# Row products on GpSimd and ScalarE, one block of four of an inversion on GpSimd, and projection tiles in other stages

## The edit

The 32 row products are made on GpSimd, in place in the buffer of the loaded row, and summed on ScalarE; that buffer has two rows for three. The four input tiles of the pooling are projected at the end of the projection stage, into a tile that outlives it, while six of the gate tiles (the first gate of channel tiles 0 to 5) move from the inversion to the pooling stage. In the inversion GpSimd solves the last of the four blocks and VectorE the other three, with a wait at the end of each half; the gate tiles left there are ordered anew, and none stands ahead of the first half's turned matrices.

```diff
+UORDER = (3, 2, 1, 0)
+UPAD = max(WINDOWS) // 2
+EARLY_A = 6
...
-    NM, MR = 4 * KT, 3
+    NM, MR = 4 * KT, 2
     ORDER = (1, 0, 2)
     NT = 3 + 3 * NPAIR
+    NU = len(WINDOWS)
+    u_c = g["u_c"]
...
+                    src = g["wz_in"][UORDER[n - NT]] if n >= NT else g["wlora_in"] if j is None else g["wpair_in"][j]
+                    q = 0 if n >= NT else i if j is None else ORDER[i]
...
+                pool.wait_ge(s_si, 1)
+                for m in range(NM):
+                    pool.wait_ge(s_wt[m % MR], 16 * (m // MR) + 16)
+                    pool.tensor_tensor(wt[:, m % MR, :], wt[:, m % MR, :], silu[:, :], ALU.mult).then_inc(s_rp, 1)
+                pool.memset(u_c[:, :, :, :], 0.0).then_inc(s_uz, 1)
...
+                def dot(m):
+                    act.wait_ge(s_rp, m + 1)
+                    act.activation(wt[:, m % MR, :], wt[:, m % MR, :], ACT.Copy, scale=0.5, accum_out=mc[:, m:m + 1]).then_inc(s_dot, 1)
...
+                def taken(i):
+                    n = NT + i
+                    act.wait_ge(s_z, n + 1)
+                    act.activation(u_c[:, i, :, UPAD:UPAD + GRID_W], segs(n)[0][1][:, :].rearrange("p (r c) -> p r c", c=GRID_W),
+                                   ACT.Copy).then_inc(s_uc, 1)
...
                     squared(j)
+                    dot(4 * j)
                     decays(j)
+                    dot(4 * j + 1)
                     scaled(3 * j + 4)
                     high(3 * j + 6)
+                    dot(4 * j + 2)
                     gate(j)
                     rnorm(j)
                     if j:
                     high(3 * j + 7)
                     rates(j)
                     turned(j)
+                    dot(4 * j + 3)
...
+                high(NT + 2)
+                act.wait_ge(s_uz, 1)
+                for i in range(NU):
+                    taken(i)
+                    if i == 0:
+                        high(NT + 3)
...
-                def dot(m):
-                    if m >= NM:
-                        return
-                    dve.wait_ge(s_wt[m % MR], 16 * (m // MR) + 16)
-                    if m:
-                        dve.wait_ge(s_dot, m)
-                    dve.scalar_tensor_tensor(cond[:, :], wt[:, m % MR, :], 0.5, silu[:, :], ALU.mult, ALU.mult,
-                                             accum_out=mc[:, m:m + 1]).then_inc(s_dot, 1)
...
-                    dot(4 * j)
                     if j:
                         unit(j - 1)
                         keys(j - 1)
                         queries(j - 1)
-                    dot(4 * j + 1)
                     if j < NPAIR:
                         summed(j)
                         shift(3 * j + 4)
                         low(3 * j + 6)
                         bounded(j)
-                    dot(4 * j + 2)
+                    if j == NPAIR:
+                        low(NT + 2)
                     if j:
                         bonus(j - 1)
                         keys_out(j - 1)
+                    if j == NPAIR:
+                        low(NT + 3)
                     if j < NPAIR:
                         shift(3 * j + 5)
                         low(3 * j + 7)
-                    dot(4 * j + 3)
...
+                product(NT)
+                product(NT + 1)
                 pe.wait_ge(s_at, 4 * NPAIR)
                 bonus(NPAIR - 1)
+                product(NT + 2)
+                product(NT + 3)
...
+                low(0)
+                low(1)
                 pooled(0)
-                low(NW - 1)
+                low(2)
                 for j in range(4):
                     out_low(j)
                 for i in range(1, NW):
                     pooled(i)
                     pooled_low(i - 1)
+                    low(i + 2)
...
+                def gate(j):
+                    pe.wait_ge(s_lo, j + 1)
+                    if j >= 2:
+                        pe.wait_ge(s_gk, j - 1)
+                    for k in range(KT):
+                        mm = split_mm(pe, bank[j % 2][:, :], wzh[:, j % 2, k, :], wzl[:, j % 2, k, :], hx_hi[:, k, :], hx_lo[:, k, :],
+                                      k == 0, k == KT - 1)
+                    mm.then_inc(s_gp, 1)
...
+                gate(0)
+                gate(1)
                 for i in range(NW):
                     pool_product(i)
                     if i:
                         pe.wait_ge(s_plo, i)
                         for j in range(4):
                             yb(j, i - 1)
+                    gate(i + 2)
...
-    NZ = 4 * NPAIR
+    TILES = [(j, 1) for j in range(EARLY_A)] + [(j, i) for j in range(EARLY_A, NPAIR) for i in range(2)]
+    TURN = [sum(i == TILES[t][1] for _, i in TILES[:t]) for t in range(len(TILES))]
+    NZ = 2 * len(TILES)
     KH = KT // 2
+    KD = 3
...
+                steps = Chain(pool, s_pc)
+                for b in range(2):
+                    pool.wait_ge(s_gz, b + 1)
+                    pool.wait_ge(s_ric, 16 * b + 16)
+                    for u in range(HB - 1):
+                        n, w = u + 1, HB - 1 - u
+                        o = gm[:, KD, 0:n * w].rearrange("u (s t) -> u s t", s=n)
+                        steps(pool.tensor_tensor(o, gz[:, KD, 0:n, u:u + 1].broadcast_to((NU, n, w)),
+                                                 gt[b][:, KD, u:u + 1, n:HB].broadcast_to((NU, n, w)), ALU.mult))
+                        steps(pool.tensor_tensor(gz[:, KD, 0:n, n:HB], gz[:, KD, 0:n, n:HB], o, ALU.add))
+                    pool.sem_inc(s_pinv, 1)
...
-                high(0)
-                high(1)
                 act.wait_ge(s_hb, 1)
                 for i in range(NG):
                     products(0, i)
-                    gate(i)
+                high(0)
+                high(1)
                 for n in range(16):
                     turned_in(0, n)
                 for i in range(NG):
                     products(1, i)
-                    gate(4 + 2 * i)
-                    gate(5 + 2 * i)
+                    gate(2 * i)
+                    gate(2 * i + 1)
                 for n in range(16):
                     turned_in(1, n)
                     if n % 4 == 3:
-                        gate(12 + n // 4)
-                gate(16)
+                        gate(8 + n // 4)
+                gate(12)
+                gate(13)
                 turned_out(0)
-                gate(17)
-                gate(18)
+                gate(14)
+                gate(15)
                 for r in range(6):
                     inner(0, r)
                     if r % 2:
-                        gate(19 + r // 2)
+                        gate(16 + r // 2)
                 for r in range(6):
                     corner(0, r)
-                    if r % 2:
-                        gate(22 + r // 2)
-                for m in range(25, NZ):
-                    gate(m)
+                    if r == 1:
+                        gate(19)
...
                 for b in range(2):
                     if b:
                         dve.wait_ge(s_gy, b)
                         dve.wait_ge(s_rx, 8 * b)
                         ch(dve.tensor_copy(gz[:, :, :, :], eye[:, :, :].unsqueeze(1).broadcast_to((NU, 4, HB, HB))))
+                        dve.sem_inc(s_gz, 1)
                     dve.wait_ge(s_ric, 16 * b + 16)
                     for u in range(HB - 1):
                         n, w = u + 1, HB - 1 - u
-                        o = gm[:, :, 0:n * w].rearrange("u k (s t) -> u k s t", s=n)
-                        ch(dve.tensor_tensor(o, gz[:, :, 0:n, u:u + 1].broadcast_to((NU, 4, n, w)),
-                                             gt[b][:, :, u:u + 1, n:HB].broadcast_to((NU, 4, n, w)), ALU.mult))
-                        ch(dve.tensor_tensor(gz[:, :, 0:n, n:HB], gz[:, :, 0:n, n:HB], o, ALU.add))
-                        if u % 2 and m0 < (17, NZ)[b]:
+                        o = gm[:, 0:KD, 0:n * w].rearrange("u k (s t) -> u k s t", s=n)
+                        ch(dve.tensor_tensor(o, gz[:, 0:KD, 0:n, u:u + 1].broadcast_to((NU, KD, n, w)),
+                                             gt[b][:, 0:KD, u:u + 1, n:HB].broadcast_to((NU, KD, n, w)), ALU.mult))
+                        ch(dve.tensor_tensor(gz[:, 0:KD, 0:n, n:HB], gz[:, 0:KD, 0:n, n:HB], o, ALU.add))
+                        if u % 2 and u > 1 and m0 < (14, NZ)[b]:
                             low(m0)
-                            if m0 % 4 == 3:
-                                gated((m0 - 7) // 4)
+                            if m0 >= 5 and m0 % 2 and TILES[(m0 - 5) // 2][1] == 1:
+                                gated((m0 - 5) // 2)
                             m0 += 1
+                    dve.wait_ge(s_pinv, b + 1)
                     dve.sem_inc(s_inv, 1)

```

More of the change, by code:

```diff
@@ L133, in build @@
             hx_lo = sb(mid, "hx_lo", [P, KT, SEQ], F32R)
[L134 to L141, removed]
+            with ExitStack() as pooling:
```

(148 more changed lines are left out.)

84 lines of the change are left out of this document (42 added, 42 removed).

## The computation

```python
def ada_split(cond, w_mod, b_mod):
    m = jax.nn.silu(cond) @ w_mod + b_mod
    return jnp.split(m, 6, axis=-1)
...
def rwkv_step(S, inp):
    r, w, k, v, a, b = inp
    sa = jnp.einsum('bdhvk,bdhk->bdhv', S, a)
    S = S * w[..., None, :] + sa[..., None] * b[..., None, :] + v[..., None] * k[..., None, :]
    return S, jnp.einsum('bdhvk,bdhk->bdhv', S, r)
...
def pool_branch(u, mean_fn, w_pool, pool_scale, w_b_out):
    outs = [jnp.einsum('btc,cd->btd', mean_fn(u[..., j * POOL_GROUP:(j + 1) * POOL_GROUP], win), w_pool[j])
            for j, win in enumerate(POOL_WINDOWS)]
    return (jnp.concatenate(outs, axis=-1) * pool_scale) @ w_b_out

def merge_branches(z, ya, mean_fn, b_gate, w_pool, pool_scale, w_b_out, w_o):
    yb = pool_branch(z[..., SHIFT_COLS:SHIFT_COLS + D_B], mean_fn, w_pool, pool_scale, w_b_out)
    gates = jax.nn.sigmoid(z[..., SHIFT_COLS + D_B:] + b_gate)
    m = gates[..., :D_MODEL] * ya + gates[..., D_MODEL:] * yb
    return m @ w_o
```

## Baseline

| | us |
|---|---|
| median of three runs | 2539.57 (2539.25 to 2540.54) |
| the profiled execution's own time | 2535.24 |
| its span | 2533.4 |
| busy: TensorE matmuls | 2013.9 (79%) |
| busy: VectorE | 1661.4 (66%) |
| busy: ScalarE | 853.6 (34%) |
| busy: GpSimd | 680.0 (27%) |

### One profiled run, no edit

One profiled execution on the slowest core, in us unless ns is written; L12 is line 12 of the kernel. 1 busy time (PEld: TensorE's weight loads), 2 busy tenths in 40 slices (PEclk: granted clock), 3 DMA queues, 4 the chain that ended last, 5 costly groups with the idle time before them and its releaser, 6 DMA issues.

```text
span 2533.4 us, 40846 instructions
## 1 busy us (share of the span) xinstructions
PE 2013.9 (79%) x16281; PEld 1230.6 (49%) x16281; DVE 1661.4 (66%) x3506; ACT 853.6 (34%) x1682; POOL 680.0 (27%) x577
## 2 busy tenths in 40 slices
PE   5999947888678788887899887777777777778877
PEld 3766635666667776575455432333333333333332
DVE  4699964687034344554776777777777777777764
ACT  4666633465434343223223222222222121212121
POOL 0000020000112121002344445444444444444441
PEclk8999978988689999898999999999989999988999
DMA  6477653523443231436999999999999999999995
GB/s 240 155 254 250 224 204 143 186 72 117 176 166 140 104 137 45 169 117 242 421 420 415 383 420 416 420 421 419 421 419 421 420 421 419 421 420 421 421 421 214
DMA packets 136029, 742.01 MB, mean 293 GB/s; under 512 B 17920, under 2 KB 25120, under 8 KB 69280
## 3 DMA queue, kind: packets, MB, share of 16 engines
q0 software_dynamic: 73728, 536.90, 51.1%
q1 hardware_dynamic: 60960, 200.41, 21.8%
q10 hardware_dynamic: 1152, 2.10, 0.2%
HBM read 683.67 MB, written 55.69 MB: 292 GB/s over the span
## 4 chain that ended last, share of the span: by engine, by line
DMA 30%; PE 15%; DVE 4%; issue 3%; ACT 2%; POOL 0%; DVEq 0%; ACTq 0%
DMA uv<-in_uv_in,ic 30%; PE bank L2654 13%; DVE junk L2539 2%; DMA scores_dram<-later 1%; PE bank L92 1%; PE bank L94 1%; PE bank L93 1%; ACT dg L2451 1%; PE bank L2635 1%; POOL uv L2374 0%; DVE wql L2503 0%; ACT ge L2446 0%; ACT L2446 0%; DVE gc_ L2544 0%; ACT L2291 0%
## 5 line engine op out<-in xcount | busy, mean ns | idle before, releaser
L2654 PE MATMUL bank<-uv,dg 128*128 128x512 f32 x1664 | 816.1, 648 | 212.2 <-ACT dg L2451 212.1
L2654 PEld LDWEIGHTS bank<-uv,dg 128*128 128x128 f32 x1664 | 335.4, 206 | 682.8 <-issue 404.3
L2374 POOL DMA_INDIRECT uv<-in_uv_in,ic x416 | 478.2, 1150 | 627.8 <-PE bank L2654 556.5
L2539 DVE SCALAR_TENSOR_TENSOR junk<-uv,gr 128x1024 f32<-128x1024 f32 x416 | 510.1, 1226 | 185.7 <-DMA uv<-in_uv_in,ic 158.1
L2446 ACT ACTIVATE ge<-dt_ 128x4 f32<-128x4 f32 (+1 forms) x130 | 26.7, 205 | 945.1 <-DVE junk L2539 945.0
L2654 PE MATMUL bank<-uvx,dg 128*128 128x512 f32 x384 | 185.7, 641 | 52.5 <-ACT dg L2451 52.5
L2451 ACT ACTIVATE dg<-ident,gc_ 128x128 f32<-128x128 f32 x512 | 163.9, 390 | 31.2 <-DVE gc_ L2544 29.1
L2539 DVE SCALAR_TENSOR_TENSOR junk<-uvx,gr 128x1024 f32<-128x1024 f32 x96 | 117.7, 1226 | 58.6 <-DMA uvx<-in_uv_in,ic 56.0
L2654 PEld LDWEIGHTS bank<-uvx,dg 128*128 128x128 f32 x384 | 76.4, 204 | 161.7 <-issue 90.1
L2374 POOL DMA_INDIRECT uvx<-in_uv_in,ic x96 | 114.5, 1193 | 120.8 <-PE bank L2654 110.4
L92 PE MATMUL bank<-hx_hi,wzh 128*128 128x512 f32 x160 | 70.5, 440 | 34.9 <-DVE wzl L984 19.4
(11 more groups left out here) (362 smaller groups left out, 3704.7 us busy)
## 6 DMA issues: line engine op xcount, KB each, us to landing
pair_record<-rec SPq DMA_DIRECT2D x32, 768.0 KB, 4.9
wt<-in_wrow_in SPq DMA_DIRECT2D x32, 512.0 KB, 4.4
wraw<-in_wpair_in SPq DMA_DIRECT2D x24, 512.0 KB, 3.6
xb<-pair_record SPq DMA_DIRECT2D x16, 768.0 KB, 6.2
wm<-in_wmod SPq DMA_DIRECT2D x4, 2048.0 KB, 20.9
wz<-in_wz_in SPq DMA_DIRECT2D x32, 256.0 KB, 3.3
wraw<-in_wq_in SPq DMA_DIRECT2D x16, 512.0 KB, 6.4
uv<-in_uv_in,ic POOLq DMA_INDIRECT x416, 28.1
```

The costliest lines, as they stand in the source:

```text
L2374: pool.indirect_dma_start(ring(i), None, g["uv_in"], bass.IndirectOffsetOnAxis(ap=ic[:, s % ICR, k:k + 1], axis=0)).then_inc(su[row_slot[i ...
L2539: dve.scalar_tensor_tensor(junk[:, :], ring(i)[:, 0:D], 1.0, hc[:, t % 2, :], ALU.mult, ALU.mult, accum_out=dt[:, k:k + 1]).then_inc(s_ud, 1)
L2654: mm = pe.matmul(acc(t, c)[:, :], dg[:, n % 2, k, :], ring(i)[:, D + 512 * c:D + 512 * c + 512], start=h == 0 and q == 0 and k == 0, stop= ...
```

## Measured

Run time went up by 0.8%.

The changed kernel takes 2559.73 us (median of seven runs, 2551.03 to 2564.41) for 2539.25 before in the same comparison: a ratio of 1.008, 95% interval 1.0063 to 1.0096, some 20 us slower.

What follows compares the result with a forecast made beforehand. Stages run one after another, so each one's gain or loss reaches the end; with VectorE and GpSimd taking turns, 0 + 3 + 5 - 39 + 42 = +11 us gave 2551 us, range 2498 to 2578.

Steps and rivals of the forecast that it cites:

- take turns: Projection and inversion: VectorE operations with two SBUF inputs and GpSimd operations exclude each other; total +11 us, chance about two in three.
- the two readings: Whole kernel: engines side by side, -43 us (about 2497 us), or VectorE and GpSimd taking turns, +11 us.
- priced at +3 us: Projection under turns: 0 for the row products, +3 us for four input tiles and two more weight splits at its end.
- the offloaded products come out even: Projection: GpSimd's row products, 1.84 us each, are longer than those removed, so under turns the stage gains nothing, 0 us.
- the sum: Three stages under turns: projection 0 + 3, pooling + 5, inversion - 39 + 42, together +11 us.
- the 12 us that the prediction gave the offload: Projection, engines side by side: 39 us of row products leave VectorE, TensorE's share leaves about 12 us to gain.
- the four input tiles at the stage's end: Projection's end: takes the four input tiles and two more weight splits, +3 us.
- Pooling was priced right: Pooling: six tiles for four, about 11 us more for a TensorE that idled 15 of 65, estimated +5 us.
- 39 us gained: Inversion: three blocks of four save about 22 us, twelve weight splits leaving some 8, an earlier start 9.
- 42 taken back by turns: Inversion: GpSimd's 10,912 elements in each half at 1.8 ns, 39 us for both halves, 42 with overheads.
- 9 were forecast: Inversion's start: without gate tiles ahead of it, it saves 9 us.
- the forecast of 1.84 us for the row product: Projection: each row product on GpSimd takes 1.84 us, longer than the 1.219 us product removed from VectorE.

## Looking back

### Why the prediction was right about the outcome, and which of its terms were wrong

It forecast 2551 us, slower by 11, on the ground that VectorE operations with two SBUF inputs and GpSimd operations would take turns; it gave this two chances in three. The kernel took 2559.73 us, slower by about 20. The mechanism was right, for GpSimd operations that read SBUF; the total came as near as it did partly by luck, as two errors in the inversion cancelled, and the range, 2498 to 2578, was wide enough for almost any course between the two readings.

**The main cause is the turn-taking, and it was measured.** With GpSimd's reads of SBUF taken away (zero fills in place of its products and steps, the rest of the kernel unchanged) one run took 2509.5 us, some 50 less than the changed kernel and 29 less than before. VectorE's three-block steps fell from 0.882 and 0.859 us to 0.705 and 0.708, its weight splits from 1.897 to 1.216 us, its scans from 2.678 to 1.745. That the fills are also shorter is not the reason: splits that ran through fills still took 1.22 us. Nor is the granted clock: in the inversion it was 0.73 in the changed kernel and 0.76 with fills, in the projection 0.96 and 0.99. In the projection VectorE gave up 32 products worth 39.0 us, with 2.7 us of accumulator reads, and GpSimd's reads lengthened its other operations by 40.1 us (274.8 us busy with them, 234.7 without): it got back next to nothing. Operations that read PSUM and one SBUF tile did not grow: the shift of 511 elements took 0.745 us on average in the changed kernel and 0.746 before, and one that ran from 340.87 us, wholly inside a GpSimd product (339.28 us, 3.11 long), took 0.75.

The Trainium skill, "SBUF — State Buffer", section "Who interferes with whom", says that a VectorE instruction with two SBUF inputs contends with a GpSimd instruction that reads SBUF, and not with one that only writes it. The traces agree on both sides: 1.897 us for a split in a kernel with GpSimd reads, 1.216 with fills alone. The same page, section "SBUF: two separate sides", has the loser wait for the whole instruction of the other. The traces agree, but for the last 0.13 to 0.14 us of the operation: the split at 325.86 us, undisturbed 1.216 long, ended 1.08 us after the product that it met, and an inversion step of 0.76 us ended 0.62 us after the short GpSimd operation that it met. What a turn costs VectorE is what is left of GpSimd's operation when VectorE comes upon it: 2.2 us for that split, which came 0.09 us behind the product's start, and 0.33 us for that step, which came in the middle of an operation.

**The projection was priced at +3 us and lost 18.4.** Two terms were wrong. First, I let the offloaded products come out even. With them put back on VectorE the stage took 313.4 us instead of 325.3, so the offload cost 11.8; between the two kernels with the inversion's blocks back on VectorE it was 8.2 (322.1 and 313.9), so 8 to 12 us is what the runs bear. Turn-taking by itself only cancels VectorE's relief: VectorE was busy 274.8 us with the products on GpSimd and 271.9 with them back. The rest is VectorE's waiting, some 9 us more, in good part for ScalarE, which the sum had left out: against the kernel with all work back on VectorE, VectorE waited 6.4 us more ahead of the third tile's shift (9.8 for 3.4) and 3.3 more ahead of a scan, but 2.8 less ahead of other shifts, and TensorE waited 10.5 more (23.5 for 13.0) for ScalarE's decay values. ScalarE has 40.6 us of sums more in its order and waited 12.3 us for GpSimd's products. The sums alone are not what lengthened the stage: with fills and all 32 sums left, TensorE's wait was 12.3 us and the stage 15 us shorter than with the products on VectorE (whether it would be shorter still without the sums was not tried). The 15 are near the 12 us that the prediction gave the offload for engines running side by side, though its rows, 6.8 idle us of TensorE in 90, give 18 over 240 us.

Second, the four input tiles at the stage's end cost about 7 us, not 3. They bring four splits of 1.22 us, and as the trace reads VectorE was the engine to wait for in the last pair as well as behind it, so all 4.9 count, where I took two. In the kernel with all work back the modulation rows left 4.2 us after VectorE's last operation for 0.4 before, because TensorE turns them only behind the last input tile. A hand-over to the pooling shorter by 1.7 us took back some of that. This split of the 7 us is read from the trace and was not tried piece by piece.

**Pooling was priced right**: +5 forecast, +5.8 measured, with TensorE busy 60.9 us for 52.4, 8.5 more where I had taken 11.

**The inversion came out right by two errors that cancel, which is luck.** Forecast: 39 us gained and 42 taken back by turns, +3; measured -1.8. With GpSimd's reads taken away the stage was only 26.4 us shorter than before, and the turns took back 24.6. The gain was too large because the gate tiles, and their loads, were moved behind the first half's matrices. VectorE starts its steps only 4.1 us earlier (38.7 us into the stage for 42.8, where 9 were forecast), then waits 7.5 us in that half for a gate tile's weights, whose load is issued behind those of all eight pairs. The half took 76.4 us where it had taken 67.1; without GpSimd's reads, but with such a wait, it took 66.4. The second half gained, 65.2 us for 71.5. The price of the turns was too large because I took all of GpSimd's time as VectorE's loss. The lengthened steps add 20.3 us (62 times 177 and 151 ns), the splits between them 3.4. VectorE pays only for what is left of an operation when it comes upon it, and GpSimd ran some ten of its operations while VectorE stood waiting for the gate tile.

**What stays of the sum.** Moving the tiles without any GpSimd work made the kernel 2545.8 us, slower than before too (ratio 1.0041, 1.0014 to 1.0068). So the change loses with and without the offload. About 7 us of the three stages' 22 are the tiles, and some 15 the two kinds of GpSimd work.

### What to carry to other kernels

Before giving GpSimd a share of an elementwise stage, look at what VectorE does meanwhile: if its operations read two tensors from SBUF, each that meets a GpSimd read waits for its end, and a slower engine (2.4 us for a product that VectorE made and summed in 1.2) makes the total longer. GpSimd work fits beside VectorE operations that read PSUM; as fills that read nothing it fitted beside operations with two SBUF inputs too. And when work is moved off a busy stage, check the order it lands in: a weight split placed between the steps of a chain makes the chain wait for whatever feeds that split, here a load that stood behind others.

### What the runs showed of the hardware

GpSimd's product of two full 128x1024 float32 tensors took at least 2.396 us, 2.3 ns an element, where its 128x1536 products in the scan had taken 2.76 us, 1.8 ns an element; the forecast of 1.84 us for the row product was too low.

The turns are exact, for long operations and short ones. In the changed kernel 21 weight splits and 7 scans started inside a row product, and each ended its undisturbed length, less 0.13 to 0.14 us, after that product. Of the inversion's 124 VectorE steps 92 started inside a GpSimd operation, and they ended their undisturbed length, less 0.14 us on average (0.08 to 0.15), after it; the other 32 kept their length to within 0.07 us. It holds the other way too: a split that started at 137.54 us, 0.44 before a product, kept its 1.22 us, and the product took 3.01 for 2.40.

A VectorE copy, with one SBUF input, is held even by a fill: the copy of 128x24 elements at 313.32 us in the kernel with fills alone took 2.08 us, where it takes 0.17 otherwise, and ended 0.03 us after a GpSimd fill (313.12 us, 2.25 long).
